# Convolution input projections: ten of twelve chunks by seven products of half-size blocks, gate low parts at the end of the stage

## The chip, the cores and the metric

The kernel runs on one core of a Trainium2 chip. The metric is device time in microseconds (us), the median over runs of the whole kernel. The engines are named as in the profile: PE (TensorE, matmuls) with PEld (its weight loads), DVE (VectorE), ACT (ScalarE), POOL (GpSimd) and SP (SyncE, which issues the loads of weights).

## The reference, cut to what matters

Four layers on 512 tokens of width 1024, in float32. The change touches the third, the short convolution, only:

```python
def short_conv_mixer(h, w_in, conv_w, w_out):     # h: (1, 512, 1024), w_in: (1024, 3072)
    bcx = h @ w_in
    b_gate, c_gate, u = jnp.split(bcx, 3, axis=-1)
    y = b_gate * causal_depthwise_conv3(c_gate * u, conv_w)
    return y @ w_out                              # w_out: (1024, 1024)
```

The convolution has three taps along the tokens and one weight for each tap and channel. After it comes a SwiGLU feed-forward layer, `(silu(h @ w_gate) * (h @ w_up)) @ w_down`, of inner width 2816.

## The kernel before

Every matrix product is made of three in a reduced format (float32r): each operand is split into a high part (an ACT copy that rounds) and a low part (the rest, a subtraction on DVE or POOL), and high by high, high by low and low by high are summed in PSUM (`mm3`, lines 2176 to 2178). The tokens' activations lie turned, as `h_high` and `h_low` (8 blocks of 128 channels by 512 tokens). Weights come in pieces of 128 x 2048 through two raw buffers (`w_raw`), alternating (`s` is 0 or 1; a pair is one of each); ACT writes `w_high`, POOL (eight slices of 256 columns in `low`) or DVE writes `w_low`, and a semaphore each (`w_full`, `w_high`, `w_split`, `used`, `raw_free`, `pair_free`) hands a buffer on. The order of the work is written out by hand, one queue for each engine, and the stages follow the list `RING`.

The stages around the change, in order: `oout` (output of the layer before, with its norm and the turning of the new `h`), `cu`, `b`, `aout`, `gu0`, `dn0`.

- `cu`: four pairs, eight pieces; piece f gives the 128 channels f of `c_gate` and of `u`. A piece takes 48 matmuls of 512 columns on PE (`in_stage`, `chunk`). ACT copies the `c_gate` product to `gate_buf`, DVE multiplies it with the `u` product into `conv_in`, and three more DVE instructions (the taps, lines 1874 to 1876) make `conv_out`. The first pair is cut in two halves of the tokens, since the second half of `h` is ready later (`turn(2)` and `turn(3)` put the last two blocks of tokens into PSUM, ACT and DVE split them, and `h_ready` counts them).
- `b`: two pairs, four pieces of two tiles of `b_gate`. DVE multiplies with `conv_out`, ACT and DVE split the result into `y_high` and `y_low`.
- `aout`: `y @ w_out`, two pairs, then residual, norms and turning.
- `gu0`: gate and up projections of the feed-forward, 22 pieces (11 pairs). The first pair is done as above ("classical"). The other 20 go by seven products of half-size blocks: the four 512 x 128 blocks of the weights and the four blocks of `h` (two halves of the channels, two halves of the tokens) are combined by sums, and seven products with half as many channels and 256 columns each replace eight. Per piece PE runs 7 x 12 = 84 matmuls of 256 columns (`multiply`). Around them, DVE makes four weight sums (`sums`), three of the seven low parts (`slot_low`), and `evacuate`, which joins the products: `combine` three times (the third sets free the PSUM bank into which the sixth product goes; PE waits for it with `join_ready`), `joined`, and the product of the two projections. ACT makes seven high parts (`slot_high`) and the activation of one projection; POOL makes four low parts (`slot_low`, two slices each). At the start of such a stage there is more to do: POOL adds high and low of `h` (line 696, eight instructions), and DVE, ACT and POOL make four sums of blocks of `h` with their high and low parts, while PE is at the classical pair.
- `dn0`: the down projection. Only the first piece of each of the two buffers is small there (1024 columns): ACT copies it right behind the last products of `gu0` (lines 1196 and 1205) and POOL makes its low part.

`boundary` is the code for the norms and the residual behind an output stage; `seven_act`, `seven_dve`, `seven_pool` and `seven_stage` are the four engines' parts of a stage by seven products.

Of the kernel before, what the change touches and what calls it, by code (L numbers as in the profile page):

```python
# [13 lines left out]
P = 128  # L14
# [36 lines left out]
for _name, _count in (("ada_b", 48), ("c", 8), ("pool_b", 8), ("pool_scale", 8), ("q_g", 2), ("kv_g", 1), ("conv", 24),  # L51
# [17 lines left out]
    ("cu", 4, (2, 2)),  # L69
    ("b", 2, (2, 2)),  # L70
# [19 lines left out]
SEVEN = ("gu0", "gu1")  # L90
# [14 lines left out]
N_SEVEN = F_TILES - 2  # L105
# [6 lines left out]
GATED = {}  # L112
_n = 0
for _name, _count in (("zb", 8), ("zu", 8), ("b", 8), ("gu0", F_TILES), ("gu1", F_TILES)):
    GATED[_name] = _n
    _n += _count
# [87 lines left out]
def program(nc, a, out):  # L204
    with ExitStack() as ctx:
# [49 lines left out]
        def dz(name, offset, shape, dt=F32):  # L255
# [59 lines left out]
        yc = dz("conv_out", 0, [P, K, S])  # L315
        cw = dz("conv_in", 4096, [P, 2 + S])
        cv = dz("conv_sum", 4704, [P, S])
        yH, yL = dz("y_high", 8192, [P, K, S], F32R), dz("y_low", 12288, [P, K, S], F32R)
# [8 lines left out]
        a11, a12, a21, hs1, hs2, hs3, hs4 = (dz(n, 3072 + 1024 * j, [P, 2, K // 2, P]) for j, n in enumerate(  # L327
            ("a11", "a12", "a21", "h_sum1", "h_sum2", "h_sum3", "h_sum4")))
# [87 lines left out]
        for name in ("zu", "cu", "b"):  # L416
            PF[name] = n
            n += BASE[name].pairs
        PF["gu0"] = n
        SG, n = {}, 0  # L420
        for name, c in (("zu", 8), ("cu", 8)):
            SG[name] = n
            n += c
# [4 lines left out]
        class Seven:  # L428


            def __init__(self, name):
                self.name, self.B = name, BASE[name]
                self.layer = SEVEN.index(name)
                self.q = TR["aout"] if name == "gu0" else TR["wo"]
                self.chunks = self.layer * N_SEVEN
                self.product = self.layer * N_SEVEN * SLOTS
                self.wsum = self.layer * N_SEVEN * 4
                self.join = self.layer * N_SEVEN * 4
                self.pool = self.layer * N_SEVEN * len(POOL_SLOTS)
                self.dve = self.layer * N_SEVEN * len(DVE_SLOTS)  # L440
                self.silu = self.layer * (N_SEVEN + 1) * 2
                self.gated = GATED[name]

# [17 lines left out]
        EARLY = ["cu", "gu0", "gu1", "dn0", "dn1"]  # L461
# [7 lines left out]
        def _(sp):  # L469
# [108 lines left out]
            for c in range(1, 8):  # L578
# [3 lines left out]
                if c == 3:  # L582
                    sp.wait_ge(gate_low, 2 + GATED["b"])
# [25 lines left out]
            with sp.Fori(1, 4) as i:  # L609
                for s in range(2):  # L610
                    load("oout", i, s, deep(s, w_in["o_w_out"], i * 4 + s * 2))
            with sp.Fori(0, 4) as i:
# [2356 lines left out]
```

## Time and profile before

| what | value |
|---|---|
| median of 3 runs (lowest, highest) | 1827.58 us (1825.05, 1827.87) |
| time of the profiled execution | 1825.34 us |
| span of its trace, first to last instruction | 1823.5 us |
| granted clock, mean | 0.997 |
| PE busy, of the span | 1768.3 us, 97% |
| DVE, ACT, POOL busy | 59%, 44%, 44% |

The profiled execution took 1.84 us more than the span of its trace, which lies around the first and the last instruction. Busy PE means that a matmul was in flight; matmuls overlap, so their starts, not their durations, tell how fast they follow each other.

### The profile page before, as it was taken

To read this page: it belongs to the slowest core of one execution; us is meant where nothing else is said; L and a number is where in the kernel's file an instruction comes from. 1 tells how busy PE (TensorE), PEld (TensorE's weight loads), DVE (VectorE), ACT (ScalarE), POOL (GpSimd) and SP (SyncE) were. 2 spreads that over 40 slices of the span, in tenths; PEclk is the share of its full clock that TensorE was granted. 3 is DMA by queue.
4 is the path that set the end of the run, shared out by engine and by line. 5 is a ranking of instruction groups with operands and counts; after the bars stand their busy time and mean duration, and the time that the engine had idled before them with its cause. 6 is when DMAs were issued, how large, how long until landed. Compare 5 with 4: busy or idle time off the path is not lost.

```text
span 1823.5 us, 29057 instructions
## 1 busy us (share of the span) xinstructions
PE 1768.3 (97%) x10272; PEld 1533.2 (84%) x10272; DVE 1079.0 (59%) x1935; ACT 799.7 (44%) x1325; POOL 794.1 (44%) x968
## 2 busy tenths in 40 slices
PE   6999999989999999899999999999998999999998
PEld 5788888878887878888889999888965789999886
DVE  6774876476667654633187777412657388776312
ACT  3423331365655553422265555423556465555322
POOL 0365455440101061166466666463422176666461
PEclk9999999999999999999999999999999999999999
DMA  9543565321211233133323344322321123333321
GB/s 322 177 139 93 150 185 192 103 77 38 71 41 52 69 132 110 55 108 115 103 60 111 98 111 119 127 93 93 106 73 47 47 70 104 104 106 101 128 92 69
DMA packets 208788, 191.08 MB, mean 105 GB/s; under 512 B 10443, under 2 KB 188482, under 8 KB 208706
## 3 DMA queue, kind: packets, MB, share of 16 engines
q1 hardware_dynamic: 208064, 189.69, 33.4%
q8 instruction: 51, 0.84, 0.2%
q10 hardware_dynamic: 642, 0.29, 0.1%
q14 instruction: 31, 0.25, 0.0%
HBM read 187.86 MB, written 2.10 MB: 104 GB/s over the span
## 4 chain that ended last, share of the span: by engine, by line
PE 69%; issue 14%; POOL 7%; DVE 6%; ACT 3%; DMA 1%; SPq 0%; POOLq 0%; DVEq 0%; ACTq 0%
PE PS L2176 22%; PE PS L2177 22%; PE PS L2178 22%; POOL w_low L729 2%; POOL slot_low L712 2%; POOL w_low L743 1%; ACT w_high L820 1%; POOL a L696 1%; PE PS L2304 1%; DVE probs L2116 1%; DMA x<-in_x 1%; POOL w_low L753 1%; DMA w_raw<-in_o_w_out 0%; DVE ada_part L1356 0%; PE PS L2878 0%
## 5 line engine op out<-in xcount | busy, mean ns | idle before, releaser
L729 POOL TENSOR_TENSOR w_low<-w_raw,w_high 128x256 fp32r<-128x256 f32 x585 | 473.5, 845 | 633.7 <-ACT w_high L820 618.6
L820 ACT ACTIVATE w_high<-w_raw 128x2048 fp32r<-128x2048 f32 (+3 forms) x104 | 192.0, 1846 | 425.0 <-PE PS L2178 395.9
L2176 PE MATMUL PS<-h_high,w_high 128*128 128x512 f32 (+1 forms) x848 | 311.7, 368 | 9.3 <-DVE h_low L1641 2.4
L712 POOL TENSOR_TENSOR slot_low<-w_raw,slot_high 128x256 fp32r<-128x256 f32 x320 | 251.4, 812 | 144.2 <-ACT slot_high L1185 142.5
L2177 PE MATMUL PS<-h_low,w_high 128*128 128x512 f32 (+1 forms) x848 | 304.5, 359 | 0.0
L2178 PE MATMUL PS<-h_high,w_low 128*128 128x512 f32 (+1 forms) x848 | 304.3, 359 | 0.0
L2176 PEld LDWEIGHTS PS<-h_high,w_high 128*128 128x128 f32 x848 | 161.4, 190 | 38.8 <-issue 10.5
L2176 PE MATMUL PS<-h_sum_high,slot_high 128*128 128x256 f32 x640 | 181.5, 284 | 1.9 <-DVE joined L1978 1.3
L2178 PEld LDWEIGHTS PS<-h_high,w_low 128*128 128x128 f32 x848 | 161.3, 190 | 24.0
L2177 PE MATMUL PS<-h_sum_low,slot_high 128*128 128x256 f32 x640 | 181.1, 283 | 0.0
L2178 PE MATMUL PS<-h_sum_high,slot_low 128*128 128x256 f32 x640 | 181.1, 283 | 0.0
L2177 PEld LDWEIGHTS PS<-h_low,w_high 128*128 128x128 f32 x848 | 161.6, 191 | 20.4 <-issue 0.7
L2176 PE MATMUL PS<-h_high,slot_high 128*128 128x256 f32 x480 | 136.0, 283 | 1.3 <-ACT PS L1199 1.3
L2176 PE MATMUL PS<-w_high,ff_high 128*128 128x512 f32 x352 | 137.2, 390 | 0.0
L2178 PE MATMUL PS<-w_high,ff_low 128*128 128x512 f32 x352 | 137.0, 389 | 0.0
L2177 PE MATMUL PS<-w_low,ff_high 128*128 128x512 f32 x352 | 136.9, 389 | 0.0
L2177 PE MATMUL PS<-h_low,slot_high 128*128 128x256 f32 x480 | 135.8, 283 | 0.0
L2178 PE MATMUL PS<-h_high,slot_low 128*128 128x256 f32 x480 | 135.8, 283 | 0.0
L2176 PEld LDWEIGHTS PS<-h_sum_high,slot_high 128*128 128x128 f32 x640 | 122.8, 192 | 2.8 <-issue 1.8
L2178 PEld LDWEIGHTS PS<-h_sum_high,slot_low 128*128 128x128 f32 x640 | 122.8, 192 | 0.0
L2177 PEld LDWEIGHTS PS<-h_sum_low,slot_high 128*128 128x128 f32 x640 | 122.8, 192 | 0.0
L1185 ACT ACTIVATE slot_high<-w_raw 128x512 fp32r<-128x512 f32 x160 | 100.2, 627 | 46.0 <-PE PS L2178 43.4
(367 smaller groups left out, 3788.8 us busy)
## 6 DMA issues: line engine op xcount, KB each, us to landing
w_raw<-in_f_gate_up SPq DMA_DIRECT2D x88, 512.0 KB, 4.9
w_raw<-in_f_down SPq DMA_DIRECT2D x40, 512.0 KB, 4.2
w_raw<-in_e_w_in SPq DMA_DIRECT2D x32, 512.0 KB, 5.3
gains<-in_ada_w SPq DMA_DIRECT2D x16, 1024.0 KB, 5.3
w_raw<-in_a_w_in SPq DMA_DIRECT2D x24, 512.0 KB, 4.5
w_raw<-in_o_w_in SPq DMA_DIRECT2D x20, 512.0 KB, 4.2
ada_raw<-in_ada_w SPq DMA_DIRECT2D x8, 1024.0 KB, 12.2
w_raw<-in_e_w_out SPq DMA_DIRECT2D x16, 512.0 KB, 6.4
```

Source lines behind the costliest of these rows:

```text
L696: ins = nc.gpsimd.tensor_tensor(dst[:, b, j:j + 2, :], hH[of].bitcast(F32), hL[of].bitcast(F32), ALU.add)
L712: ins = nc.gpsimd.tensor_tensor(slotL[j][:, piece], src[:, piece], slotH[j][:, piece].bitcast(F32), ALU.subtract)
L729: ins = nc.gpsimd.tensor_tensor(WL[s][:, piece], raw[s][:, piece], WH[s][:, piece].bitcast(F32), ALU.subtract)
L743: ins = nc.gpsimd.tensor_tensor(WL[1][:, piece], raw[1][:, piece], WH[1][:, piece].bitcast(F32), ALU.subtract)
L753: nc.gpsimd.tensor_tensor(WL[1][:, h:], raw[1][:, h:], WH[1][:, h:].bitcast(F32), ALU.subtract).then_inc(pool_half, 1)
L820: nact(WH[s][:, 0:n], raw[s][:, 0:n], ACT.Copy).then_inc(w_high[s], 1)
L1185: nact(slotH[j][:, :], (b11, wsum2, t3, wsum1, b21, b22, wsum4)[j][:, :], ACT.Copy).then_inc(slot_high, 1)
L2116: ins = v.tensor_tensor_reduce(p2[n % 3][:, h, w:], raw_sc[:, h, w:], window[:, w:], 1.0, MASKED, ALU.add, ALU.max, st[:, 0, h:h + 1])
L2176: mm(dst, lh, rh, start=first, stop=False, skip_group_check=True)
L2177: mm(dst, lh, rl, start=False, stop=False, skip_group_check=True)
L2178: return mm(dst, ll, rh, start=False, stop=last, skip_group_check=True)
L2304: ins = tr(two(2 * t if b is None else b)[:, k, :], src[:, k * P:(k + 1) * P], ident)
```

## The change

`cu` and `b` become one stage `cub` of six pairs. Its first pair stays classical; the other ten pieces go by seven products, with the code of `gu0`, in which ACT copies where it took the SiLU. Six of them give a tile of `c_gate` and one of `u` (the taps are then computed on DVE inside `evacuate`, read from the PSUM bank `silu_out`), four give two tiles of `b_gate`. The split of `y` moves to the end: four of the eight high parts are made in the last pair, the others in the next stage, and the low parts are made after tile 0 and 1 behind the last piece. The weights of `aout` are copied in full width (2048 columns) where those of `dn0` are copied in half.

```diff
-    ("cu", 4, (2, 2)),
-    ("b", 2, (2, 2)),
+    ("cub", 6, (2, 2)),
-SEVEN = ("gu0", "gu1")
+SEVEN = ("cub", "gu0", "gu1")
+N_SEVEN = {"cub": 10, "gu0": F_TILES - 2, "gu1": F_TILES - 2}
+CONV_CHUNKS = 6
...
-        EARLY = ["cu", "gu0", "gu1", "dn0", "dn1"]
+        EARLY = ["gu0", "gu1", "dn0", "dn1"]
...
@@ sync @@
             with sp.Fori(0, 4) as i:
                 for s in range(2):
-                    load("cu", i, s, twin(s, w_in["a_w_in"], i * 256 + s * P + D, D))
-            with sp.Fori(0, 2) as i:
+                    load("cub", i, s, two_tiles(s, w_in["a_w_in"], i * 256 + (s * P + D), i * 256 + (s * P + 2 * D)))
+            with sp.Fori(4, 6) as i:
                 for s in range(2):
-                    load("b", i, s, cols(s, w_in["a_w_in"], i * 512 + s * 256))
+                    load("cub", i, s, two_tiles(s, w_in["a_w_in"], i * 512 + (s * 256 - 2048), i * 512 + (s * 256 + P - 2048)))
...
@@ gpsimd @@
-                if name == "cu":
+                if name == "cub":
                     low(0, 0)
-                    low(1, 1)
-                    first = 2
-                elif name in SEVEN:
+                if name in SEVEN:
                     seven_pool(Seven(name))
                     continue
...
@@ scalar: seven_act @@
+                first_size = CHUNK if nxt == "aout" else D
+                gate = ACT.Copy if v.name == "cub" else ACT.Silu
...
-                        nact(WH[0][:, 0:D], raw[0][:, 0:D], ACT.Copy).then_inc(w_high[0], 1)
+                        nact(WH[0][:, 0:first_size], raw[0][:, 0:first_size], ACT.Copy).then_inc(w_high[0], 1)
...
+                if v.name == "cub":
+                    for i in range(1, last):
+                        pair(i)
+                    y_high(v, 0)
+                    y_high(v, 1)
+                    evacuate(last, 0, (last, 1))
+                    y_high(v, 2)
+                    y_high(v, 3)
+                    evacuate(last, 1, None)
+                    return
...
+            def mixer_highs(v):
+                for s in range(2):
+                    y_high(v, 4 + 2 * s)
+                    y_high(v, 5 + 2 * s)
+                    split_high("aout", 1, s)
...
-            boundary("aout", True)
+            seven_act(Seven("cub"), "aout")
+            boundary("aout", True, lambda: mixer_highs(Seven("cub")))
...
@@ vector @@
-            split_low("cu", 1, 0)
...
-                    steps.link(v.scalar_tensor_tensor(yc[:, f, :], cw[:, 2:], tap(2), cv[:, :], ALU.mult, ALU.add))
...
@@ vector: seven_dve, evacuate @@
-                    f = i * 2 + s
-                    tt(ff[:, f, :], silu_out, joined[:, 0:2, :].rearrange("p a n -> p (a n)"), ALU.mult).then_inc(prod_ready, 1)
+                    other = joined[:, 0:2, :].rearrange("p a n -> p (a n)")
+                    if v.name != "cub":
+                        f = i * 2 + s
+                        tt(ff[:, f, :], silu_out, other, ALU.mult).then_inc(prod_ready, 1)
+                    elif n < CONV_CHUNKS:
+                        steps.link(tt(silu_out, silu_out, other, ALU.mult))
+                        convolve(silu_out, n + 2).then_inc(prod_ready, 1)
+                    else:
+                        f = (n - CONV_CHUNKS) * 2
+                        tt(yc[:, f, :], silu_out, yc[:, f, :], ALU.mult)
+                        tt(yc[:, f + 1, :], other, yc[:, f + 1, :], ALU.mult).then_inc(prod_ready, 1)
...
                 def classical(s):
                     dve.wait_ge(silu_ready, v.silu + s + 1)
-                    nc.vector.tensor_tensor(ff[:, s, :], buf[s][:, :], PS[:, 2 * s + 1, :], ALU.mult).then_inc(prod_ready, 1)
+                    dst = cw[:, :] if v.name == "cub" else ff[:, s, :]
+                    nc.vector.tensor_tensor(dst, buf[s][:, :], PS[:, 2 * s + 1, :], ALU.mult).then_inc(prod_ready, 1)
+                    if v.name == "cub":
+                        dve.wait_ge(prod_ready, v.gated + s + 1)
+                        steps.link(convolve(cw[:, :], s))
...
+                if v.name == "cub":
+                    for i in range(first_pair + 1, last):
+                        pair(i)
+                    y_low(0)
+                    y_low(1)
+                    evacuate(last, 0, (last, 1), None)
+                    evacuate(last, 1, None, None)
+                    for f in range(2, K):
+                        y_low(f)
+                    return
...
+            def convolve(u, f):
+
+                def tap(j):
+                    return vec[:, f + (ROWS["conv"] + K * j):f + (ROWS["conv"] + K * j) + 1]
+
+                dst = yc[:, f, :]
+                steps.link(v.tensor_scalar(dst, u, tap(2), None, ALU.mult))
+                steps.link(v.scalar_tensor_tensor(dst[:, 1:], u[:, :S - 1], tap(1), dst[:, 1:], ALU.mult, ALU.add))
+                return v.scalar_tensor_tensor(dst[:, 2:], u[:, :S - 2], tap(0), dst[:, 2:], ALU.mult, ALU.add)
...
@@ tensor @@
-            in_stage("cu", (TR["oout"], turn))
-            in_stage("b")
+            seven_stage(Seven("cub"), turn)
             turn = turner("aout", 1, x_hat)
-            out_stage("aout", yH, yL, lambda kt: pe.wait_ge(gate_low, 2 + GATED["b"] + kt + 1), left("gu0"), turn=turn)
+            out_stage("aout", yH, yL, lambda kt: pe.wait_ge(gate_low, 2 + LOWS["b"] + kt + 1), gates_left(Seven("cub")), turn=turn,
+                      order=(2, 0, 3, 1))
```

`steps.link` lets DVE wait for the instruction that it just issued. The rest of the diff moves buffers (`yc`, `y_high`, `y_low`, the sums of `h`) and counts semaphores.

## Rows read from the trace of the kernel before

**Rows 1.** Stages: stretch, length, then busy us (count) by engine, PEclk, DMA.

```profile
760.00:765.00 5.00, 5.00 (x25) 5.00 (x25) 0.00 (x0) 0.00 (x0) 0.00 (x0) 0.52 0.00 0
...
774.00:882.00 108.00, 108.00 (x478) 89.45 (x477) 32.60 (x43) 25.44 (x23) 66.64 (x80) 1.00 0.35 108
...
975.00:1158.60 183.60, 183.59 (x1531) 183.39 (x1529) 133.59 (x216) 95.06 (x182) 111.12 (x144) 1.00 0.36 103
```

**Rows 2.** Timeline of PE, `cu` to `aout`: start, length, instruction, [idle before, releaser].

```profile
756.21 1.09 PE L2304 MATMUL PS<-small,x_hat 128*128 128x128 f32 x8 [2.08 <-DVE x_hat L1649]
759.68 0.58 PE L2176 MATMUL PS<-h_high,w_high 128*128 128x256 f32 x1 [2.37 <-DVE h_low L1641]
...
773.53 0.40 PE L2176 MATMUL PS<-h_high,w_high 128*128 128x512 f32 x1
...
882.34 0.39 PE L2176 MATMUL PS<-w_high,y_high 128*128 128x512 f32 x1
```

**Rows 3.** Timeline of DVE, one piece late in `gu0`.

```profile
1088.24 0.69 DVE L2002 TENSOR_TENSOR joined<-PS,partial 128x512 f32<-128x512 f32 x1 [0.54 <-PE PS L2178]
...
1089.58 0.69 DVE L2011 TENSOR_TENSOR ff<-PS,joined 128x512 f32 x1
...
1098.32 0.69 DVE L2002 TENSOR_TENSOR joined<-PS,partial 128x512 f32<-128x512 f32 x1 [0.53 <-PE PS L2178]
```

**Rows 4.** Timeline of DVE, the first piece of `cu`: product and last tap.

```profile
772.68 0.69 DVE L1872 TENSOR_TENSOR conv_in<-gate_buf,PS 128x512 f32<-128x512 f32 x1 [0.23 <-DVE conv_in L1862]
...
775.14 0.75 DVE L1876 SCALAR_TENSOR_TENSOR conv_out<-conv_in,vec,conv_sum 128x512 f32 x1 [0.22 <-DVE conv_sum L1875]
```

**Rows 5.** Instructions on `conv_sum`: nanoseconds shortest/median/longest, first and last start.

```profile
L1875 DVE SCALAR_TENSOR_TENSOR conv_sum<-conv_in,vec,conv_sum x8: 750/998/1001, 774.2 to 843.0; 128x512 f32<-128x512 f32 x8
```

**Rows 6.** Timeline of DVE, in front of `cu` and behind `aout`.

```profile
743.51 2.28 DVE L1366 TENSOR_TENSOR w_low<-w_raw,w_high 128x2048 fp32r<-128x2048 f32 x1
...
929.06 1.23 DVE L1905 TENSOR_TENSOR x<-x,scaled 128x1024 f32<-128x1024 f32 x1
...
933.76 1.93 DVE L1905 TENSOR_TENSOR x<-x,scaled 128x1024 f32<-128x1024 f32 x1
```

**Rows 7.** Timeline of POOL: full low part, sums of `gu0`, half low part.

```profile
895.47 5.59 POOL L729 TENSOR_TENSOR w_low<-w_raw,w_high 128x256 fp32r<-128x256 f32 x8 [4.37 <-ACT w_high L820]
...
934.89 8.24 POOL L696 TENSOR_TENSOR a<-h_high,h_low 128x256 f32<-128x256 f32 x8 [0.29 <-POOL w_low L753]
...
1155.68 2.82 POOL L729 TENSOR_TENSOR w_low<-w_raw,w_high 128x256 fp32r<-128x256 f32 x4 [6.02 <-ACT w_high L1196]
```

**Rows 8.** Timeline of PE, `gu0`: first product, idle times of its start, first of `dn0`.

```profile
954.42 0.28 PE L2176 MATMUL PS<-h_high,slot_high 128*128 128x256 f32 x1
...
962.41 0.36 PE L2176 MATMUL PS<-h_sum_high,slot_high 128*128 128x256 f32 x1 [0.64 <-DVE joined L1978]
966.19 0.39 PE L2176 MATMUL PS<-h_high,slot_high 128*128 128x256 f32 x1 [0.68 <-ACT PS L1199]
973.96 0.35 PE L2176 MATMUL PS<-h_sum_high,slot_high 128*128 128x256 f32 x1 [0.32 <-POOL slot_low L712]
...
1158.59 0.46 PE L2176 MATMUL PS<-w_high,ff_high 128*128 128x512 f32 x1
```

**Rows 9.** Timeline of DVE, start of `gu0`.

```profile
941.29 1.22 DVE L1641 TENSOR_TENSOR h_low<-PS,h_high 128x1024 fp32r<-128x1024 f32 x1 [0.22 <-ACT h_high L973]
...
959.32 0.42 DVE L1978 TENSOR_TENSOR partial<-PS,first_copy 128x256 f32<-128x256 f32 x1 [2.33 <-ACT first_copy L1190]
...
971.54 0.42 DVE L1978 TENSOR_TENSOR partial<-PS,first_copy 128x256 f32<-128x256 f32 x1
...
973.40 0.41 DVE L1978 TENSOR_TENSOR joined<-PS,partial 128x256 f32<-128x256 f32 x1
```

**Rows 10.** Timeline of ACT: a full high part, a half one before `dn0`.

```profile
882.60 1.92 ACT L820 ACTIVATE w_high<-w_raw 128x2048 fp32r<-128x2048 f32 x1 [7.99 <-PE PS L2178]
...
1154.54 1.06 ACT L1196 ACTIVATE w_high<-w_raw 128x1024 fp32r<-128x1024 f32 x1 [4.00 <-PE PS L2178]
```

More of the change, by code:

```diff
@@ L109 @@
 EARLY_FF = 6
[L112 to L116, printed above, removed]
+GATED, LOWS = {}, {}
+for _of, _b in ((GATED, ("cub", 12)), (LOWS, ("b", 8))):
+    _n = 0
+    for _name, _count in (("zb", 8), ("zu", 8), _b, ("gu0", F_TILES), ("gu1", F_TILES)):
+        _of[_name] = _n
+        _n += _count
 ADA_FIRST = 2 * K // 2
@@ L415, in program @@
         PF, n = {}, CREDIT
[L416 to L423, printed above, removed]
+        PF["zu"], PF["cub"] = n, n + BASE["zu"].pairs
+        SG = {"zu": 0}
         TR = {"eout": 1, "oout": 2, "aout": 3, "dn0": 4, "q": 5, "wo": 6}
@@ L433, in __init__ @@
                 self.layer = SEVEN.index(name)
[L434 to L441, printed above, removed]
+                self.q = TR[{"cub": "oout", "gu0": "aout", "gu1": "wo"}[name]]
+                self.count = N_SEVEN[name]
+                self.chunks = sum(N_SEVEN[other] for other in SEVEN[:self.layer])
+                self.product = self.chunks * SLOTS
+                self.wsum = self.chunks * 4
+                self.join = self.chunks * 4
+                self.pool = self.chunks * len(POOL_SLOTS)
+                self.dve = self.chunks * len(DVE_SLOTS)
+                self.silu = (self.chunks + self.layer) * 2
                 self.gated = GATED[name]
+                self.a = conv_sums if name == "cub" else gate_sums
             def landed(self, i, s):
@@ L1106, in _ @@
             ln_root(1, 1)
[L1107 removed]
+            split_high("cub", 0, 0)
             square_x(T + 2, 1)
@@ L1111, in _ @@
             ln_root(1, 2)
-            act.wait_ge(w_full[1], BASE["cu"].full[1] + 16 * BASE["cu"].dmas[1])
+            act.wait_ge(w_full[1], BASE["cub"].full[1] + 16 * BASE["cub"].dmas[1])
             act.wait_ge(used[1], B.use[1] + 3)
@@ L2464, in eout_bank @@
                 if t < 2:
-                    left("cu")(t)
+                    left("cub")(t)
                 elif t == 2:
@@ L2701, in seven_stage @@
                         turn(2)
+                        if v.name != "cub":
+                            turn(3)
+                    classical(s, slice(0, HALF_TOK), (1,))
+                    if s == 1 and v.name == "cub":
                         turn(3)
-                    classical(s, slice(0, HALF_TOK), (1,))
                 pe.wait_ge(h_ready, T * v.q + 4)
```

135 lines of the change are left out of this document (52 added, 83 removed).

## The prediction

> **What bounds the kernel now.** I read the page first, then the table of stages, then the timelines of PE, DVE, POOL and ACT from the end of `oout` to the start of `dn0`. The page's chain is mostly PE. In the table of stages PE is busy for all 108 us of the stretch that the change replaces [rows 1], and DVE for 32.6 us of it, which is 30%. In `gu0`, whose code the new stage borrows, PE is as full (183.59 of 183.60 us), but DVE is busy for 133.59 us, 73% [rows 1]. So the change shortens PE's work in a stretch where only PE counts, and it takes DVE there from 30% to over 73%. What has to be asked is where DVE, or a weight made too late, takes PE's place.
>
> The stretch that counts runs from 773.53, where the third piece starts with 512 columns, to 882.34, where `aout` starts [rows 2]: 108.8 us for ten pieces.
>
> **The gain.** A piece by seven products takes 10.08 us (1098.32 - 1088.24, one turn of DVE's loop while PE is full) [rows 3]. Ten take 100.8 us, so the gain is 108.8 - 100.8 = 8.0 us if PE never waits. The term is firm.
>
> **Before the stage: POOL's sums.** POOL's eight additions of high and low of `h` take 8.24 us in `gu0` [rows 7]. They now start as soon as two blocks of tokens are ready, in the stretch that ends with PE idle for 2.08 and 2.37 us because DVE is late with the norm of the last block [rows 2]. DVE works there without a break, so what it loses moves the start at 759.68. That POOL slows it is seen behind `aout`: the same addition took 1.23 us, and 1.93 us when POOL was at work [rows 6]. I count one `w_low` of 2048 columns (2.28 us [rows 6]), twice that size, and three instructions of 1024 that read x. At 0.7 us for each 1024 columns that would be 1.4 + 2.1 = 3.5 us, but POOL's earlier low parts already run beside such instructions in this stretch; I take 1.5 us, with 0 and 3.5 as ends.
>
> The Trainium skill (SBUF — State Buffer, "Who interferes with whom") says that a DVE instruction with two inputs in SBUF competes with a GpSimd instruction that reads SBUF, and one with at most one input there does not. The addition above has two and agrees. If each of the four instructions had to wait out one whole addition of POOL (8.24 / 8 = 1.03 us), the term would be 4.1 us and the sum below +7.1 us. By that rule the taps that read PSUM are free of POOL, those of the first two pieces are not.
>
> **The start of the stage.** The taps cost, from the end of the product (772.68 + 0.69) to the end of the last (775.14 + 0.75), 2.52 us [rows 4]. In the first two pieces they read SBUF twice while POOL makes low parts: the second tap is 0.75 us or 1.00 us [rows 5], so 2.8, and 0.2 for the wait on the last one, as between two taps [rows 4]: 3.0 us. Those that read PSUM I put at 2.7 us, 0.2 for the slower first tap (between 2.5 and 3.0).
>
> Take `gu0` as the pattern. There PE starts its first product 954.42 - 942.51 = 11.9 us after the last block of `h` is ready (941.29 + 1.22) [rows 8, 9], and idles 0.64, 0.68 and 0.32 us, in sum 1.64 us, in its first pieces [rows 8]. The last of these is at the sixth product of the second piece, 973.96 [rows 8], which needs the third `combine` of that piece, over at 973.81 [rows 9]: DVE has just caught up. Before it DVE waits 2.33 us at 959.32 [rows 9], for the ACT copy behind the fourth weight sum. In `cub` PE starts later, 773.53 - 759.68 = 13.85 us after the last block, since its clock is at half after the idle time (0.52 in rows 1, the level of 1.2 GHz): 1.9 us more time for DVE. Against that stand the taps that come before this same `combine`: those of the first piece delay the sums and with them the ACT copy, 3.0 us; those of the second run beside ACT, in the 2.33 us, and cost 3.0 - 2.3 = 0.7; those of the first piece by seven products cost 2.7. PE's idle time is 1.6 + 3.0 + 0.7 + 2.7 - 1.9 = 6.1 us. Behind the waiting sixth product stands the rest of PE's queue. Ends: 1.6 (all covered) and 7.5 (the taps at 3.0, the 2.33 us not usable for half).
>
> **The steady pieces.** With taps DVE has no room left. Counted from `joined` at 1088.24, its product ends at 1090.27 [rows 3]; with the taps 1093.0; the chain from the first `combine` to the end of the third is 2.27 us when DVE is never idle (973.81 - 971.54) [rows 9]: 1095.2. PE wants its sixth product five sevenths of 10.08 us behind the seventh of the piece before, 1088.24 + 7.2 = 1095.4. So it just fits, and an instruction delayed by POOL (0.25 us, rows 5) does not. I take 0.2 us for each of the five pieces that follow taps, 1.0 us, with 0 and 2.5 as ends. The pieces of `b_gate` have one product of 0.69 us instead and fit. The two low parts of `y` in front of the last pair, too.
>
> **The end of the stage.** ACT may write `w_high` for `aout` only when the fourth product of the last piece is done: its buffer holds the slots of the first four. In `gu0` this is at 1154.54, the copy takes 1.06 us [rows 10] and POOL's four slices end at 1155.68 + 2.82 = 1158.50 [rows 7], just in time for `dn0` at 1158.59 [rows 8]. Now the copy is 2048 columns, 1.92 us [rows 10], and POOL has eight slices, 5.59 us without company [rows 7]: 1154.54 + 1.92 + 0.1 + 5.59 = 1162.15, and PE starts at about 1162.3, that is 3.7 us later; beside DVE's last products a little more: 3.9 us, ends 3.6 and 4.8. Before, the full low part of the next weights was made under a piece of 10.9 us (108.8 / 10). The cover is gone, as nothing follows in PE's queue that needs other weights. The low parts of y, the second weight buffer and the remaining high parts have four tiles of `aout` (11 us) as cover and cost nothing; were it gone, six low parts of about 0.7 us (the width of line 2002 in rows 3) would cost 4 us. The loads take the same bytes in twice as many pieces for `b_gate`; they are issued while the piece before runs, a cover of 10 us, and the two loads of gains behind them on SP's queue are wanted only at the end of `aout`.
>
> **The sum.** -8.0 + 1.5 + 6.1 + 1.0 + 3.9 = +4.5 us. Against the profiled execution's 1825.34 us (span 1823.5, and 1.84 around it) that is 1829.8. That execution was 2.2 us below the median of the runs shown, 1827.58, which gives 1832.1; I predict 1832. What a measurement of this kernel can tell from no change is about 0.2%, 3.7 us, so 4.5 us is slower, but not by much.
>
> **Rivals.** *The clock falls in the new wait.* Where PE had been idle for 2.08 and 2.37 us, with eight transposes between, the next 5 us ran at a granted clock of 0.52 [rows 1, 2], which loses 5 x 0.48 = 2.4 us. If the 3.9 us in front of `aout` does that too, the change costs 4.5 + 2.4 = +6.9 us, 1834.5. Against it: the single waits of 0.64 and 0.68 us were followed by matmuls at once, and no row has a single wait of 3.9 us. The Trainium skill (TensorE: Matmul & The Clock Gate, "What's actually happening") says that the clock falls back to half when the array has been idle; the trace agrees for the stretch at 760, and no row here shows whether a single wait of 3.9 us is enough.
>
> *The taps are covered at the start.* If ACT and PE are late there anyhow and DVE's taps fill gaps, the start costs the 1.6 us of `gu0`, the sum is 0.0 and the time 1827.6. Place: the sixth product of the first two pieces by seven. It decides, against "slower", when the idle time there is under 5.2 us. For it: DVE idles 2.33 us in `gu0`. Against it: its other work from there to 973.8 is dense.
>
> *The weights of `aout` are ready in time.* If POOL's eight slices end before PE does, 3.9 us go and the sum is +0.6, 1828.2. Against it speaks the order: the copy cannot start before the fourth product, 4.1 us before the end (1158.59 - 1154.54), and the two steps take 7.5 us [rows 7, 8, 10]. Only together with covered taps does the change come out faster: 0.0 - 3.9 = -3.9 us, 1823.7.
>
> **How the numbers follow.** Chances: the forecast 0.43, the clock 0.17, covered taps 0.23, weights in time 0.05, both of these 0.12. The first two are slower, 0.60; the next two are the same, 0.28; the last is faster, 0.12. The likeliest is the forecast, 1832. The high ends of the unknown costs give -8.0 + 3.5 + 7.5 + 2.5 + 4.8 = +10.3 us, all at once; with the clock 1840. I end the range at 1837, since not all will be high. At the low end it takes in covered taps and stops at 1826, so that it leaves out the case of both and a part of the others. The forecast's own range is 1829 to 1835.
>
> **What would show it.** Right: PE's start of the second half of `cub` 1 to 2 us later than 759.7 after `h_low`; idle of PE at the sixth product (released by DVE `joined`) in the first two pieces by seven, in sum 4 us or more; DVE busy over 85% in the six pieces with taps and pieces of 10.1 to 10.5 us; one wait of 3.6 to 4.8 us at the first matmul of `aout`, released by POOL `w_low`. Wrong: pieces of 10.08 us from the second on, PE idle under 2 us at the start, or `aout` starting without a wait; and a change elsewhere, in `gu0` or behind, of more than 1 us, for which I found no reason.

## The result and the profile after

The changed kernel takes 1831.87 us (median of 7 runs, 1830.72 to 1833.56), the kernel before on the same chip 1826.93 us (7 runs, 1825.05 to 1828.24). The ratio is 1.0031, with a 95% interval of 1.0022 to 1.0040: 4.9 us slower. The forecast was 1832 us, slower by 4.5 us. The profiled execution took 1832.05 us (span 1830.3, mean clock 0.994), 6.7 us more than that of before; DVE's share of the span went from 59% to 63%, POOL's from 44% to 45%, ACT's from 44% to 46%, PE's from 97% to 96%.

PE of the changed kernel, from the end of `oout` to the end of `aout`, answers to [rows 2, 8]:

```profile
734.92 1.09 PE L2317 MATMUL PS<-small,x_hat 128*128 128x128 f32 x8 [0.22 <-DVE x_hat L1657]
...
757.85 1.97 PE L2317 MATMUL PS<-small,x_hat 128*128 128x128 f32 x8 [2.10 <-DVE x_hat L1657]
762.19 0.58 PE L2191 MATMUL PS<-h_high,w_high 128*128 128x256 f32 x1 [2.37 <-DVE h_low L1649]
...
776.35 0.28 PE L2191 MATMUL PS<-h_high,slot_high 128*128 128x256 f32 x1
...
780.15 0.38 PE L2191 MATMUL PS<-h_sum_high,slot_high 128*128 128x256 f32 x1 [0.76 <-DVE conv_in L2004]
786.23 0.35 PE L2191 MATMUL PS<-h_sum_high,slot_high 128*128 128x256 f32 x1 [1.52 <-DVE joined L1955]
789.92 0.39 PE L2191 MATMUL PS<-h_high,slot_high 128*128 128x256 f32 x1 [0.59 <-ACT PS L1184]
799.58 0.36 PE L2191 MATMUL PS<-h_sum_high,slot_high 128*128 128x256 f32 x1 [2.21 <-DVE joined L1955]
...
883.05 0.28 PE L2193 MATMUL PS<-h_high,slot_low 128*128 128x256 f32 x1
886.71 0.50 PE L2191 MATMUL PS<-w_high,y_high 128*128 128x512 f32 x1 [3.38 <-POOL w_low L729]
...
887.55 0.63 PE L2191 MATMUL PS<-w_high,y_high 128*128 128x512 f32 x1
887.97 0.63 PE L2192 MATMUL PS<-w_low,y_high 128*128 128x512 f32 x1
...
935.02 0.35 PE L2191 MATMUL PS<-h_high,w_high 128*128 128x256 f32 x1 [1.09 <-POOL w_low L729]
```

Four waits of PE stand at the start of the ten pieces (0.76, 1.52, 0.59 and 2.21 us, 5.08 in sum), none between 799.58 and 883.05, and one of 3.38 us at the first matmul of `aout`. Soon behind that one the matmuls start 0.43 us apart (from 887.55 to 890.53), not 0.23 as later. The windows say the same by the clock (columns as in [rows 1], the third number from the end is the granted clock; two stretches of the classical pair, the ten pieces, the start of `aout`):

```profile
758.00:760.00 2.00, 1.82 (x8) 1.42 (x8) 0.00 (x0) 0.14 (x1) 0.00 (x0) 0.50 0.00 0
762.00:768.00 6.00, 5.81 (x27) 5.81 (x28) 4.91 (x7) 3.14 (x3) 2.38 (x2) 0.50 0.00 0
776.00:883.00 107.00, 101.92 (x844) 101.17 (x843) 89.85 (x145) 54.15 (x102) 61.87 (x79) 1.00 0.38 108
886.70:893.00 6.30, 6.29 (x20) 5.04 (x21) 5.06 (x5) 0.00 (x0) 6.17 (x6) 0.73 0.46 166
```

DVE in the same trace: before the stage while POOL makes its sums, the first classical piece, and a steady piece with taps:

```profile
740.73 1.82 DVE L1644 SCALAR_TENSOR_TENSOR x<-x,mv,gains 128x1024 f32<-128x1024 f32 x1
742.59 1.64 DVE L1645 SCALAR_TENSOR_TENSOR x<-x,stat,gains 128x1024 f32<-128x1024 f32 x1
744.16 2.83 DVE L1374 TENSOR_TENSOR w_low<-w_raw,w_high 128x2048 fp32r<-128x2048 f32 x1
747.13 1.23 DVE L1622 TENSOR_TENSOR hf<-PS,gains 128x1024 f32<-128x1024 f32 x1
748.39 1.68 DVE L1627 SCALAR_TENSOR_TENSOR x<-x,hf 128x1024 f32<-128x1024 f32 x1
...
772.15 0.87 DVE L2060 TENSOR_SCALAR y<-conv_in,vec 128x512 f32<-128x512 f32 x1
773.05 1.11 DVE L2061 SCALAR_TENSOR_TENSOR y<-conv_in,vec,y 128x511 f32<-128x511 f32 x1
...
812.81 0.69 DVE L1979 TENSOR_TENSOR joined<-PS,partial 128x512 f32<-128x512 f32 x1 [0.62 <-PE PS L2193]
...
814.77 0.75 DVE L2060 TENSOR_SCALAR y<-PS,vec 128x512 f32<-128x512 f32 x1
815.56 0.75 DVE L2061 SCALAR_TENSOR_TENSOR y<-PS,vec,y 128x511 f32<-128x511 f32 x1
816.34 0.75 DVE L2062 SCALAR_TENSOR_TENSOR y<-PS,vec,y 128x510 f32<-128x510 f32 x1
...
818.86 0.42 DVE L1955 TENSOR_TENSOR joined<-PS,partial 128x256 f32<-128x256 f32 x1
...
822.89 0.69 DVE L1979 TENSOR_TENSOR joined<-PS,partial 128x512 f32<-128x512 f32 x1 [0.61 <-PE PS L2193]
```

And POOL, its sums and the low part of `aout`, with ACT's copy before it:

```profile
740.04 10.62 POOL L696 TENSOR_TENSOR conv_sum_a<-h_high,h_low 128x256 f32<-128x256 f32 x8 [0.80 <-DVE h_low L1649]
...
879.11 1.92 ACT L1181 ACTIVATE w_high<-w_raw 128x2048 fp32r<-128x2048 f32 x1 [3.36 <-PE PS L2193]
...
881.10 5.55 POOL L729 TENSOR_TENSOR w_low<-w_raw,w_high 128x256 fp32r<-128x256 f32 x8 [6.88 <-ACT w_high L1181]
```

The kernel before at the same places: PE at the turning near 735, DVE without POOL beside it, and PE at the start of `gu0`.

```profile
735.18 1.09 PE L2304 MATMUL PS<-small,x_hat 128*128 128x128 f32 x8 [0.22 <-DVE x_hat L1649]
...
740.99 1.28 DVE L1636 SCALAR_TENSOR_TENSOR x<-x,mv,gains 128x1024 f32<-128x1024 f32 x1
...
747.20 1.22 DVE L1619 SCALAR_TENSOR_TENSOR x<-x,hf 128x1024 f32<-128x1024 f32 x1
...
928.54 0.35 PE L2176 MATMUL PS<-h_high,w_high 128*128 128x256 f32 x1 [0.76 <-POOL w_low L729]
```

**Where the time went.** I count from a point that both traces have, the turning near 735 (735.18 before, 734.92 after). The second half of the classical pair starts 24.50 us after it before and 27.27 us after it now: +2.77. Of this 1.91 are the four DVE instructions above that took 1.82, 1.64, 2.83 and 1.68 us, where without POOL they take 1.28, 1.28, 2.28 and 1.22; 0.88 are the eight transposes, 1.97 us where it was 1.09 [rows 2]. From there to the first product by sevens it is 14.16 us, before it was 13.85 to the third piece: +0.31, as the clock now stays at half for 5.9 us behind the start of that half and before for 5.2. The ten pieces: 100.8 + 5.08 would end them at 882.23, but the last matmul starts at 883.05, so that the next could start at 883.17. The 0.94 us between are the restarts: a wait is shown from the end of one matmul to the start of the next, and each of the four costs some 0.23 us more from start to start. With the gain of 8.0 and the last wait (886.71 - 883.17 = 3.54), the first matmul of `aout` comes 2.77 + 0.31 - 8.0 + 5.08 + 0.94 + 3.54 = 4.64 us later; in the traces it is 151.79 - 147.16 = 4.63. From there to `gu0` (935.02) it is 48.31 us, before 46.20: +2.11, some 1.5 of it the eight matmuls at 0.43 us, 0.33 the longer wait at 935.02. The sum, 6.74, is the difference of the two profiled executions, 6.71.

### The profile page after: what moved, and what is told of

Same layout as the page of the kernel before. It is cut to its first block, busy times and chain, and to the rows that moved or that the text cites. A ratio compares the mean times of both kernels' runs of the same rounds, so it can differ in the third digit from the quotient of the medians.

```text
span 1830.3 us, 30108 instructions
## 1 busy us (share of the span) xinstructions
PE 1765.7 (96%) x10632; PEld 1547.2 (85%) x10632; DVE 1152.8 (63%) x2050; ACT 834.0 (46%) x1414; POOL 816.0 (45%) x988
## 4 chain that ended last, share of the span: by engine, by line
PE 67%; issue 14%; POOL 7%; DVE 7%; ACT 3%; DMA 1%; SPq 0%; POOLq 0%; DVEq 0%; ACTq 0%
PE PS L2191 21%; PE PS L2192 21%; PE PS L2193 21%; POOL w_low L729 2%; POOL slot_low L712 2%; POOL w_low L743 1%; ACT w_high L818 1%; POOL gate_sum_a L696 1%; PE PS L2317 1%; DMA x<-in_x 1%; DVE probs L2131 1%; POOL w_low L753 1%; PE PS L2894 1%; PE PS L2882 1%; DMA w_raw<-in_o_w_out 0%
## 5 line engine op out<-in xcount | busy, mean ns | idle before, releaser
L729 POOL TENSOR_TENSOR w_low<-w_raw,w_high 128x256 fp32r<-128x256 f32 x513 | 415.4, 845 | 564.3 <-ACT w_high L818 542.2
L712 POOL TENSOR_TENSOR slot_low<-w_raw,slot_high 128x256 fp32r<-128x256 f32 x400 | 315.2, 814 | 183.2 <-ACT slot_high L1170 180.7
L2191 PE MATMUL PS<-h_high,w_high 128*128 128x512 f32 (+1 forms) x688 | 249.8, 363 | 9.8 <-POOL w_low L729 2.5
L2192 PE MATMUL PS<-h_low,w_high 128*128 128x512 f32 (+1 forms) x688 | 242.3, 352 | 0.0
L2193 PE MATMUL PS<-h_high,w_low 128*128 128x512 f32 (+1 forms) x688 | 242.2, 352 | 0.0
L2191 PE MATMUL PS<-h_sum_high,slot_high 128*128 128x256 f32 x800 | 227.0, 284 | 6.4 <-DVE joined L1955 5.0
L2192 PE MATMUL PS<-h_sum_low,slot_high 128*128 128x256 f32 x800 | 226.4, 283 | 0.0
L2193 PE MATMUL PS<-h_sum_high,slot_low 128*128 128x256 f32 x800 | 226.4, 283 | 0.0
L2191 PE MATMUL PS<-h_high,slot_high 128*128 128x256 f32 x600 | 170.1, 284 | 1.9 <-ACT PS L1184 1.9
L1170 ACT ACTIVATE slot_high<-PS 128x512 fp32r<-128x512 f32 x150 | 89.4, 596 | 109.4 <-PE PS L2193 95.9
```

The costliest lines, as they stand in the source:

```text
L712: ins = nc.gpsimd.tensor_tensor(slotL[j][:, piece], src[:, piece], slotH[j][:, piece].bitcast(F32), ALU.subtract)
L729: ins = nc.gpsimd.tensor_tensor(WL[s][:, piece], raw[s][:, piece], WH[s][:, piece].bitcast(F32), ALU.subtract)
L1170: nact(slotH[j][:, :], (b11, wsum2, t3, wsum1, b21, b22, wsum4)[j][:, :], ACT.Copy).then_inc(slot_high, 1)
L2191: mm(dst, lh, rh, start=first, stop=False, skip_group_check=True)
L2192: mm(dst, lh, rl, start=False, stop=False, skip_group_check=True)
L2193: return mm(dst, ll, rh, start=False, stop=last, skip_group_check=True)
```

## The experiments

All ran beside the kernel before. Except e4, each is an edit of the changed kernel.

| run | median us | before, same chip | ratio (95% interval) |
|---|---|---|---|
| e1 POOL's sums later | 1830.94 | 1826.29 | 1.0023 (1.0013 to 1.0033) |
| e2 first low part of `aout` on DVE | 1827.92 | 1826.29 | 1.0012 (1.0003 to 1.0021) |
| e3 no taps in the first two tiles | 1830.22 | 1826.29 | 1.0021 (1.0012 to 1.0030) |
| e4 kernel before, with eight sums | 1827.68 | 1826.29 | 1.0011 (1.0002 to 1.0020) |
| e5 no taps | 1827.03 | 1825.54 | 1.0007 (0.9998 to 1.0016) |
| e6 e1 and e2 | 1825.23 | 1825.54 | 1.0000 (0.9991 to 1.0009) |
| e7 e1 and e2, no taps | 1819.39 | 1825.54 | 0.9965 (0.9951 to 0.9979) |
| e8 e6, six taps put off one by one | 1825.29 | 1825.54 | 1.0001 (0.9992 to 1.0010) |
| e9 e6, six taps put off to `b_gate` | 1824.10 | 1825.59 | 0.9987 (0.9978 to 0.9996) |
| e10 nine put off, three of them on ACT | 1824.31 | 1825.59 | 0.9991 (0.9982 to 1.0000) |
| e11 e10, spread | 1822.77 | 1825.73 | 0.9985 (0.9976 to 0.9994) |
| e12 e9, two taps on ACT | 1824.45 | 1825.73 | 0.9990 (0.9981 to 0.9999) |

**e1, POOL's sums later.** They wait until DVE is done with the norm.

```diff
                 pool.wait_ge(h_ready, T * v.q + 2)
+                if v.name == "cub":
+                    pool.wait_ge(xhat_ready, T)
```

> The changed kernel, but POOL begins its eight sums of h for cub only when the norm of the last block of tokens is computed. Theory (POOL slows DVE there): the second half of the first pair starts about 2.8 us earlier than in the changed kernel, near 759.4 us instead of 762.2, the DVE instruction w_low of 2048 columns is back at 2.3 us from 2.8, and the kernel is 2.8 us faster than the changed one, so about +2.1 us against the kernel before instead of +4.9. Rival (the later start comes from elsewhere, or the sums are now late for DVE and the cost only moves): the start or the first weight products stay late, +4 to +5 us against before.

```profile
757.11 5.52 POOL L698 TENSOR_TENSOR conv_sum_a<-h_high,h_low 128x256 f32<-128x256 f32 x8 [16.82 <-DVE x_hat L1659]
```

Alone, the same eight sums take 5.52 us, not 10.62, and DVE's `w_low` is back at 2.29 us; the second half starts 24.50 us after the turning, as before. To `gu0` the trace is 2.0 us shorter than that of the change. So the trace bears out the theory on the cause; the median does not have its 2.8 us, it is the rival's number. The nine times fall in two groups, 1827.8 to 1828.7 (three, mean clock 0.996) and 1830.5 to 1832.0 (six, 0.993 to 0.995); the profiled one is of the second, and by the median e1 gains little on the change (+4.65 us against before, where that has +4.94). That the clock makes the two groups is argued from these means. In its trace the clock was at half behind `aout`'s wait and behind the 2.21 us at the sixth product of the second piece too, where in the profile of the change it was not:

```profile
797.18 0.36 PE L2193 MATMUL PS<-h_sum_high,slot_high 128*128 128x256 f32 x1 [2.21 <-DVE joined L1957]
...
798.00:800.00 2.00, 2.00 (x11) 2.00 (x11) 1.39 (x2) 0.27 (x1) 0.87 (x2) 0.50 0.00 1
...
882.00:892.00 10.00, 6.62 (x24) 5.22 (x23) 6.81 (x7) 3.25 (x4) 9.82 (x12) 0.83 0.30 105
```

**e2, the first low part of `aout` on DVE.** In the last piece DVE waits for PE anyhow; it makes the 2048 columns in one instruction.

```diff
                     combine(4, joined[:, 1, :], 2, partial7)
+                    if v.name == "cub" and not following:
+                        split_low("aout", 0, 0)
...
-                if last > first:
+                if name == "aout":
+                    low(0, 1)
+                elif last > first:
```

> The changed kernel, but DVE makes the whole first low part of the weights of aout (one instruction of 2048 columns, 2.3 us) in the time in which it waits for the last product; POOL starts with the second. Theory (PE waits for POOL's eight slices, and the clock falls in that wait): the wait of 3.4 us at the first matmul of aout falls below 0.6 us, the granted clock stays at 1.00 in the 6 us behind it, and the kernel is 3 us (the wait) to 5 us (wait and clock) faster than the changed one, so about 0 to +2 us against before. Rival A (the clock falls whatever the wait): only 3 us. Rival B (something else is late there too): the wait stays above 2 us, +3 or more against before.

```profile
883.08 2.29 DVE L1376 TENSOR_TENSOR w_low<-w_raw,w_high 128x2048 fp32r<-128x2048 f32 x1 [1.51 <-ACT w_high L1183]
...
882.00:892.00 10.00, 9.92 (x57) 8.60 (x57) 7.32 (x7) 4.58 (x6) 4.56 (x5) 1.00 0.31 107
```

The theory held: the wait of PE is gone and the clock stays at 1.00. From the turning to `gu0` the trace is 5.24 us shorter (3.54 of the wait, 1.7 of the clock behind it); by medians it is 1.6 us above the kernel before, where the change is 4.9 above.

**e3, no taps in the first two tiles.** Their product goes straight to `y`, so that the convolution of these tiles is left out.

```diff
-                    dst = cw[:, :] if v.name == "cub" else ff[:, s, :]
+                    dst = yc[:, s, :] if v.name == "cub" else ff[:, s, :]
...
-                        steps.link(convolve(cw[:, :], s))
```

> The changed kernel without the convolution's taps in the first two of the eight tiles of channels (the product goes straight to the place of the result). Theory (these taps on DVE delay the first pieces by seven products): PE's idle time in the first two pieces falls from 5.1 us to about 1.6 us or less, DVE still works without a break up to the second piece, and the kernel is about 3.5 us faster than the changed one, +1.4 us against before. Rival (ACT or POOL hold PE there as well): less than 1.5 us.

```profile
759.25 1.09 PE L2314 MATMUL PS<-small,x_hat 128*128 128x128 f32 x8 [2.11 <-DVE x_hat L1657]
...
796.76 0.36 PE L2188 MATMUL PS<-h_sum_high,slot_high 128*128 128x256 f32 x1 [2.19 <-DVE joined L1955]
```

The waits at the start fall from 5.08 to 2.80 us (0.61 and 2.19), not to the theory's 1.6; the 2.2 us at the sixth product of the second piece stay. To `gu0` the trace is 3.1 us shorter than that of the change, but the median (+3.93 us against before) is only 1.0 better, as the rival had it; behind the 2.19 us the clock is at half here (0.50 from 798 to 800), in the profile of the change it is not. The eight transposes took 1.09 us here, with POOL's sums as in the change, so their slowness does not come with the sums each time: the traces with the sums have 1.97 (the change, e2), 1.63, 1.57 and 1.09 us, the nine without them 1.09.

**e4, the kernel before with POOL's eight sums.** Nobody reads them.

```diff
                     low(0, 0)
+                    pool.wait_ge(h_ready, T * TR["oout"] + 2)
+                    for dst, k in ((hs1, 0), (hs2, K // 2)):
...
+                                nc.gpsimd.tensor_tensor(dst[:, b, j:j + 2, :], hH[of].bitcast(F32), hL[of].bitcast(F32), ALU.add)
                     low(1, 1)
```

> The kernel before, with eight sums of h on POOL added at the place where the changed kernel has them; nobody uses their result. Theory: DVE's five instructions beside them take 1.9 us longer in sum, the second half of the first pair starts 2 to 3 us later (from 759.7 us to about 762), and the kernel is 2 to 3 us slower than before. Rival (what is late in the changed kernel has another cause): no difference, within 0.5 us.

```profile
758.35 1.63 PE L2310 MATMUL PS<-small,x_hat 128*128 128x128 f32 x8 [2.11 <-DVE x_hat L1655]
762.35 0.58 PE L2182 MATMUL PS<-h_high,w_high 128*128 128x256 f32 x1 [2.37 <-DVE h_low L1647]
```

The second half starts 26.93 us after the turning, 2.43 later, with nothing else of the change. The median rises by 1.4 us, less than the 2 to 3 that were expected: the third piece follows the second half after 13.03 us instead of 13.85.

**e5, no taps at all.** In `evacuate` too the product goes straight to `y`.

```diff
-                        steps.link(tt(silu_out, silu_out, other, ALU.mult))
-                        convolve(silu_out, n + 2).then_inc(prod_ready, 1)
+                        tt(yc[:, n + 2, :], silu_out, other, ALU.mult).then_inc(prod_ready, 1)
```

> The changed kernel without any tap: the product goes straight to the place of the convolution's result, in all eight tiles (the convolution is left out of the result). Theory (the 2.2 us at the sixth product of the second piece, which stay when only the first two tiles lose their taps, are the taps of the first piece by seven products): that wait falls under 0.5 us, and the time is about 1827.7 us, some 2 us below the kernel without taps in two tiles. Rival (that wait comes from ACT's copy or POOL's low parts, as the waits of gu0 do): it stays at 2 us or so and the time at about 1830 us.

```profile
788.26 0.39 PE L2187 MATMUL PS<-h_high,slot_high 128*128 128x256 f32 x1 [0.61 <-ACT PS L1184]
795.97 0.36 PE L2187 MATMUL PS<-h_sum_high,slot_high 128*128 128x256 f32 x1 [0.26 <-DVE joined L1955]
```

The theory held: the 2.2 us are the taps of the first piece by sevens. Without taps 0.87 us of waits stay, less than the 1.64 of `gu0`.

**e6 and e7: e1 and e2 together, and both without taps.**

> POOL's sums later and the first low part of aout on DVE, both at once in the changed kernel; the taps as they are. Theory (the two costs are at different places and add): 2.0 us of the first and 5.2 us of the second come off 6.7 us, so about -0.5 us against the kernel before, 1825.8 us, no difference that can be measured. Rival (what the one gives is taken back at the place of the other, as the third product already waits longer when the stage starts earlier): about as with the low part on DVE alone, 1828 us.

> Both, and no taps at all (the convolution is left out of the result): what is left is the gain of seven products. Theory (the gain is 8.0 us, and only the idle time that gu0 has too, 1.6 us, stays): about -6.4 us, 1820 us. Rival (the gain is smaller than the pieces of 10.08 us make it, because something else that I have not found is lost in the stage or behind it): 1823 us or more.

Both theories held: e6 is level with the kernel before, e7 takes 6.15 us less. In e6 PE still waits 0.75, 1.50, 0.59 and 2.21 us, in e7 0.61 and 0.24, and not at all at `aout`. The gain of the seven products is there in full: in the trace of e7 it is 102.41 us from the first product to `aout`, 6.4 less than the 108.81 before; the two waits with their restarts are 1.3 us, and 0.2 more stand in front of `aout`. From the turning to `gu0` the costs nearly add: e1 takes 2.03 us off the trace of the change, e2 5.24 and e5 6.19, in sum 13.46, and e7 takes 13.07. The medians do not add so (0.3, 3.3 and 3.5 us, e7 11.1), and why stays open. They are blurred by what no edit touches: in the profiles the turning itself lies between 734.92 and 737.13.

**e8, six taps put off.** The taps of the first two tiles, one in each of the second to seventh piece, ahead of `joined`; otherwise e6.

```diff
+                    if v.name == "cub" and 1 <= n <= 6:
+                        late_tap((n - 1) // 3, (n - 1) % 3)
                     product(7)
```

> The whole computation: POOL's sums later, the first low part of aout on DVE, and the taps of the first two tiles put off, one in each of the second to seventh piece by seven products (a second buffer for the product). Theory (a steady piece leaves DVE about 0.6 us, a tap from SBUF takes 0.75 to 1.1 us, so five of these pieces grow by up to 0.3 us; the 2.2 us at the sixth product of the second piece stay): -6.4 + 2.2 + 1.5 = -2.7 us, about 1823.6 us, faster than both kernels. Rival (DVE is so full that each tap put off is paid in full at the next sixth product, 5 us in all): 1826 us, as without putting them off.

```profile
807.49 1.22 DVE L2075 SCALAR_TENSOR_TENSOR y<-conv_in,vec,y 128x511 f32<-128x511 f32 x1
...
815.34 0.36 PE L2204 MATMUL PS<-h_sum_high,slot_high 128*128 128x256 f32 x1 [0.56 <-DVE joined L1959]
```

The rival held. A tap from SBUF beside POOL takes 1.22 us where DVE has 0.6; four waits of 0.29 to 0.56 us, each with its restart, take the place of the 2.25 that go.

**e9 to e12: where DVE has room.** The tiles are taken in the order 6, 7, 4, 5, 0, 1, 2, 3, so that `b_gate` wants the classical ones last, and their taps stand in its pieces.

```diff
+CONV_TILE = (6, 7, 4, 5, 0, 1, 2, 3)
+LATE_TAPS = (((0, 0), (0, 1)), ((0, 2), (1, 0)), ((1, 1), (1, 2)))
...
+                    if v.name == "cub" and CONV_CHUNKS <= n < CONV_CHUNKS + 3:
+                        for of in LATE_TAPS[n - CONV_CHUNKS]:
+                            late_tap(*of)
                     product(7)
```

> The whole computation: POOL's sums later, the first low part of aout on DVE, the tiles of the convolution taken in the order 6, 7, 4, 5, 0, 1, 2, 3, so that the tiles of the classical pair are wanted last, and their six taps put off to the first three pieces of b_gate, two in each. Theory (a piece of b_gate has a product of 0.69 us where the others have taps of 2.34 us, so DVE has 2.3 us to spare there, and two taps from SBUF take 2.0 to 2.4 us; what stays are the 2.2 us at the sixth product of the second piece): 2.2 us above the kernel without taps, about 1821.7 us, faster than both kernels. Rival (what is put off is paid wherever it is put, as in the run before): about 1825 us.

e9 has two waits in `b_gate` (0.30 and 0.63 us). It lands between theory and rival. The two waits with their restarts are some 1.4 us that the theory did not have. Its profile also has the clock at half behind the 2.22 us, while e6 has it at 1.00 behind the same wait; that this is the rest is argued (the six of its eleven runs with a mean clock of 0.997 have a median of 1823.6 us, 1.9 above the theory still). e9, then the same place in e6:

```profile
793.68 0.36 PE L2209 MATMUL PS<-h_sum_high,slot_high 128*128 128x256 f32 x1 [2.22 <-DVE joined L1962]
...
796.00:798.00 2.00, 2.00 (x11) 2.00 (x11) 0.57 (x1) 0.33 (x1) 1.44 (x2) 0.50 0.00 0
```

```profile
796.45 0.35 PE L2197 MATMUL PS<-h_sum_high,slot_high 128*128 128x256 f32 x1 [2.21 <-DVE joined L1959]
...
798.00:800.00 2.00, 2.00 (x19) 2.00 (x19) 1.74 (x4) 1.04 (x2) 1.77 (x3) 1.00 0.00 0
```

e10 puts off the taps of the first piece by sevens too and gives the first tap of all three tiles to ACT:

```diff
+                    if v.name == "cub" and 1 <= n <= 3:
+                        f = CONV_TILE[n - 1]
+                        c = f + (ROWS["conv"] + K * 2)
+                        nact(yc[:, f, :], cw[n - 1][:, :], ACT.Copy, scale=vec[:, c:c + 1])
```

> As the run beside it, and the taps of the first piece by seven products put off too, with the first tap of each of the three tiles put off made by ACT (a copy with a weight for each channel); DVE keeps six taps, two in each of the first three pieces of b_gate. Theory (the 2.2 us at the sixth product of the second piece go; two taps of 1.2 us in a piece with 2.3 us to spare cost up to 0.2 us): about 1820 us, as without taps. Rival (ACT's three copies, or the later chain, delay the next piece's slots and make a new wait): no better than the run beside it, 1821.7 us.

The rival held: the 2.2 us go, but the third piece waits 1.20 (its predecessor is now the first with taps), and `b_gate` 1.18 and 0.64, the 1.18 behind a load:

```profile
856.85 0.84 DVE L1935 TENSOR_TENSOR PS<-w_raw 128x512 f32<-128x512 f32 x1 [1.56 <-DMA w_raw<-in_a_w_in]
...
862.31 0.38 PE L2215 MATMUL PS<-h_sum_high,slot_high 128*128 128x256 f32 x1 [1.18 <-DVE joined L1995]
```

e11 spreads DVE's six taps: one, one, two, and two in the last piece. e12 is e9 with the first taps of its two tiles on ACT.

> As the kernel with the first taps on ACT, but the six taps left to DVE are spread: one in the first piece of b_gate, one in the second, two in the third, and two in the gaps of the last piece, where DVE waits for PE. Theory (two late taps in the second piece of b_gate made DVE free a raw buffer late, so that the next load was late and DVE waited 1.6 us for it; with one it is in time): the waits of 1.2 and 0.6 us in the pieces of b_gate go, those at the start stay, and the time is about 1822.3 us, 2 us below the kernel before spreading. Rival (the load is late by itself, whenever DVE frees the buffer): the waits stay and the time too, about 1824.3 us.

> As the kernel whose classical taps are put off to b_gate, with the first tap of both tiles made by ACT: DVE keeps four taps, one, one and two in the first three pieces of b_gate; the wait of 2.2 us at the sixth product of the second piece stays. Theory (its waits of 0.3 and 0.6 us in b_gate go): about 1823.2 us, and in executions where the clock falls behind the 2.2 us up to 1.7 us more. Rival (what the waits in b_gate cost is not DVE's taps): 1824.1 us as without.

```profile
855.81 0.70 DVE L1935 TENSOR_TENSOR PS<-w_raw 128x512 f32<-128x512 f32 x1 [0.64 <-DMA w_raw<-in_a_w_in]
...
865.57 0.36 PE L2219 MATMUL PS<-h_sum_high,slot_high 128*128 128x256 f32 x1 [0.23 <-DVE joined L1966]
```

In e11 DVE waits 0.64 us for the load instead of 1.56, PE waits 0.23 us in `b_gate`, and against the kernel before the median is 1.7 us better than e10's: the theory held. e11 is 3.0 us faster than the kernel before, and so some 8 us faster than the change, which is 4.9 slower. e12 kept the 2.21 us, with the clock at 0.64 from 796 to 800, and gained nothing on e9, though its waits in `b_gate` fell from 0.93 to 0.47 us; its median lies within the theory's range and 0.3 us from the rival's, and does not decide between them.

## Why the prediction was right

**The gain, -8.0.** Right. From the second on, the pieces are 10.08 us apart to the hundredth, and e7, with the three costs out, is 6.15 us faster than before by medians and 6.4 in this stretch of its trace (8.0 less 1.3 us of waits and restarts and 0.2 in front of `aout`).

**POOL's sums, +1.5.** Right in kind, too small: 2.77 us in the trace, 1.91 of it by the four instructions that the prediction counted and the rest by transposes at half clock, which it did not count. e4 (2.43 us), e3 (1.90, with transposes of 1.09) and e1 (back to 24.50) show the cause of the 1.9; that PE's earlier wait of 1.62 us at 751.79, which the kernel before does not have, brings the clock down sooner for the transposes is argued. The low value was chosen because POOL's earlier low parts already run in this stretch; they do, but not at these instructions. What the Trainium skill says (SBUF — State Buffer, "Who interferes with whom") agrees in which instructions suffer: those with two inputs in SBUF took 0.36 to 0.55 us more, `hf`, with one, kept 1.23 us. That is less than a whole addition, which takes 0.69 us alone (5.52 / 8), so the 4.1 us that the prediction worked out from whole additions was too much. POOL loses too (10.62 us against 5.52); whether the two take turns or share, these rows do not say. An instruction with one tensor in SBUF was slowed as well: the first tap of the first tile took 0.87 us beside POOL, where the same step of the kernel before takes 0.49 beside POOL (at 787.88), and no run says why.

**The start, +6.1.** Waits of 5.08 and restarts of 0.94 are 6.0 us, so the sum was right; its parts were not quite. The taps cost 5.08 - 0.87 = 4.2 us of it (e5), 2.3 the classical tiles (e3) and 1.9 the first piece by sevens. The prediction had 3.0 + 0.7 and 2.7, 2.2 us too much, and took 1.9 off for the slower clock, of which 0.8 came (without taps 0.87 us against the 1.64 of `gu0`). The restarts, which it did not count, made up for the rest; that the sum came out is luck. It also read the wait of 0.32 us at 973.96 as DVE's, while its row names POOL's `slot_low` [rows 8]: this was over at 973.86, the `combine` at 973.81.

**Steady pieces, +1.0.** Zero: DVE waits 0.6 us for PE in each from the third piece on (0.26 in the second). The three taps from PSUM take 2.35 us, counted from the end of the product like the prediction's 2.7; the third `combine` ends 6.5 us after the start of `joined` (812.81 to 818.86 + 0.42), where PE wants it after 7.2.

**The weights of `aout`, +3.9.** 3.54 us, for the reason given: copy at 879.11 (1.92), eight slices of 5.55 us, start at 886.71. e2 removes it.

**The rivals.** Covered taps and weights in time were wrong. The mark set for the first of them, idle time under 5.2 us, was reached all the same: 3.73 us at the sixth products, 5.08 in all. The mark was no test, since restarts and clock were not in it. The falling clock came true in the profiled execution, on top of the forecast: some 1.7 us, where the rival said 2.4. The Trainium skill (TensorE: Matmul & The Clock Gate, "What's actually happening") speaks for it, and the trace now agrees that a single wait is enough: behind 3.38 us the clock fell in all four profiles that have this wait (the change, e1, e3, e5). The rival was argued away because waits of 0.64 and 0.68 us had done no harm, and no row had a longer one alone.

**The signs.** DVE was busy for 91% of a piece with taps (9.22 of 10.08 us), `aout` waited for POOL's `w_low`, and from `gu0` to the end of the trace only 0.3 us changed, all as announced. The second half came 2.5 us later, not 1 to 2, the wait at `aout` was 3.38 us, not 3.6 to 4.8, and the idle time at the sixth products 3.73, not 4 or more. Pieces of 10.08 us from the second on were named as a sign of being wrong: for the term of the steady pieces they were.

**The sum.** In the profiled executions the change costs 6.7 us, by medians 4.9. The gain and the places of three of the four costs were right, but that 4.5 came so near 4.9 is partly luck. Two things met in it: the clock was left out, and the profile of before, 1825.34 us, is 1.6 us under the median of its seven runs. The 1832 itself was added to 1827.58, the median of three runs; the seven have 1826.93, 0.65 less, and the change cost 0.44 more than forecast, so that these two nearly cancel. That the clock falls in some executions and not in others would explain why the three runs of the change with a mean clock of 0.994 took 1832.05 to 1833.56 us and the four with 0.995 or 0.996 took 1830.72 to 1831.87; this is argued from the two means, as only the first of these runs, 1832.05 us, has a trace. What decides whether it falls behind a wait of 2.2 us stays open.

## What to carry to other kernels

A stage that borrows the code of another borrows its cover too: at each end, list what was hidden by work that the new neighbour does not have, here a low part in full width where the old neighbour needed half, and taps on an engine that was still catching up. A steady piece that fits says nothing of the first two pieces, and putting work off helps only into pieces where the busy engine has room and no load waits for it. Price a new wait by the start-to-start distance and by the clock behind it, not by the idle time alone.

## What the runs showed of the hardware

- A wait of PE costs about 0.23 us more than its idle time shows (in the change, four waits, 0.94 us).
- Behind a single wait of 3.38 us the granted clock fell to half, the level of 1.2 GHz (matmuls of 512 columns 0.43 us apart instead of 0.23). Behind a single wait of 2.2 us it fell in the profiles of e1, e3, e9 and e12, and not in those of the change, e2, e6 and e8.
- A SCALAR_TENSOR_TENSOR of 512 columns takes 0.75 us with PSUM as its first input and 1.1 to 1.2 us with both in SBUF beside POOL; in the last piece of e11, while POOL is idle, 0.74 us from SBUF.
